# Gathering most of the expert rows inside the experts' block of the last layer

## The diff under test

In the last layer the routing makes two lists out of the one of row numbers. `early` keeps the rows of experts 0 to 29 and moves the others' numbers beyond the bound, `slot` keeps those of the last two experts (and of further blocks) and moves the rest beyond it; rows beyond the bound are skipped. Within the experts' block GpSimd issues eight gathers with `early`, into the third gate and up slots, once the first 30 experts are used and stored and the last down weight is there. In `combine` it issues eight more with `slot` into the same buffers. The weights' scope is closed after `combine`, the output tile lies in the third down slot, the constant for the root (`eps`) is set as VectorE's first instruction, and the load of the norm's vector no longer waits for the first gather.

```diff
+LATE = 2
+SLOT_ROWS = BLOCKS * CAP
+SKIP = 2 * NONE
@@ routing, vector
         V.tensor_scalar(r.tok[:, 0:NB], lps, float(NONE), limit[:, 0:1], ALU.add, ALU.min).then_inc(listed, 1)
+        if parted is not None:
+            link(V.tensor_scalar(row, blk, float(E - LATE), float(SKIP), ALU.is_ge, ALU.mult))
+            link(V.tensor_scalar(blk, blk, float(E - LATE), float(SKIP), ALU.is_lt, ALU.mult))
+            link(V.tensor_copy(raw[:, 0:2 * T], r.slot[:, 0:2 * T]))
+            V.tensor_tensor(r.early[:, 0:2 * T], row, raw[:, 0:2 * T], ALU.add).then_inc(parted, 1)
+            V.tensor_tensor(r.slot[:, 0:2 * T], blk, raw[:, 0:2 * T], ALU.add).then_inc(parted, 1)
+            dve.wait_ge(parted, 2)
@@ ExpertWeights.place_rest
+        if self.layer == 1:
+            T = NT - CT
+            space = [self.buf[kind, SLOTS - 1][:].rearrange("p a b -> p (a b)") for kind in "gu"]
+            parts = [half[:, i * DM:(i + 1) * DM] for half in space for i in range(PIECE // DM)]
+            self.got = [self.scope.sem(f"got{i}") for i in range(T)]
+            self.ahead = [(parts[n], self.got[n % T]) for n in range(2 * T)]
@@ experts, gpsimd, behind the last expert's own gather
+            if w.ahead:
+                last = E - LATE - 1
+                pool.wait_ge(parted, 2)
+                pool.wait_ge(gu_used, last + 1)
+                pool.wait_ge(d_used, last + 1)
+                for q in range(S):
+                    pool.wait_ge(y_free[q], 16 * (len(range(q, last + 1, S)) + 1))
+                pool.wait_ge(w.d_ready[(E - 1) % S], 16 * ((E - 1) // S + 1))
+                for n, (y_rows, got) in enumerate(w.ahead):
+                    nc.gpsimd.indirect_dma_start(y_rows, None, c.ys[:, :], bass.IndirectOffsetOnAxis(r.early[:, n:n + 1], 0),
+                                                 bounds_check=SLOT_ROWS - 1, oob_is_err=False).then_inc(got, 16)
             more.gpsimd(pool)
@@ combine
-        y = [[s.sb(f"y{b}{k}", [P, DM]) for k in range(2)] for b in range(YB)]
+        y = [[w.ahead[k * T + t][0] for k in range(2)] for t in range(T)]
...
-            sp.wait_ge(got[0], 32)
             norm.load(sp)
...
-            for t in range(T + 1):
-                if t < T:
-                    if t >= YB:
-                        pool.wait_ge(x_done, t - YB + 1)
-                    for k in range(2):
-                        nc.gpsimd.indirect_dma_start(y[t % YB][k][:], None, c.ys[:, :],
-                                                     bass.IndirectOffsetOnAxis(r.slot[:, k * T + t:k * T + t + 1], 0)
-                                                     ).then_inc(got[t % YB], 16)
+            for t in range(T):
+                pool.wait_ge(got[t], 32)
+                for k in range(2):
+                    nc.gpsimd.indirect_dma_start(y[t][k], None, c.ys[:, :],
+                                                 bass.IndirectOffsetOnAxis(r.slot[:, k * T + t:k * T + t + 1], 0),
+                                                 bounds_check=SLOT_ROWS - 1, oob_is_err=False).then_inc(got[t], 16)
...
-                    act.wait_ge(got[t % YB], 32 * (t // YB + 1))
+                    act.wait_ge(got[t], 64)
...
@@ combine, vector
+            V.memset(norm.eps[:], EPS).then_inc(norm.eps_set, 1)
             dve.wait_ge(exp_done, 2)
...
                 if t == 1:
-                    norm.prepare(dve)
+                    dve.wait_ge(norm.g_ready, 16)
@@ moe_rows, FinalNorm, backbone
     experts(nc, c, a, layer, t0, r, w)
-    w.close()
...
-        self.o = s.sb("o", [P, self.T, DM])
+        self.o = out
...
         moe_rows(nc, c, a, 1, CT, r, ew)
-        combine(nc, c, a, 1, CT, r)
+        combine(nc, c, a, 1, CT, r, ew)
+        ew.close()
```

More of the change, by code:

```diff
@@ L1761, in __init__, with routing @@
         self.gpsimd, self.tensor, self.vector, self.listed = gpsimd, tensor, vector, listed
-def routing(nc, c, layer, t0, r, s, take, take_low, banks):
+LATE = 2
+SLOT_ROWS = BLOCKS * CAP
+SKIP = 2 * NONE
+def routing(nc, c, layer, t0, r, s, take, take_low, banks, parted):
     T = NT - t0
@@ L1929, in __init__ @@
         self.buf = {}
+        self.ahead = []
         self.gu_ready = [self.scope.sem(f"gu_ready{i}") for i in range(SLOTS)]
@@ L2117, in experts @@
         yps = [s.ps(f"yps{i}", [P, 512]) for i in range(2)]
+        parted = s.sem("parted") if w.ahead else None
         route = routing(nc, c, layer, t0, r, s, carve(space[:, S * DM:]), carve(y_space[:]),
-                        (gps, ups, hps[:].rearrange("p k n -> p (k n)"), yps[1][:]))
+                        (gps, ups, hps[:].rearrange("p k n -> p (k n)"), yps[1][:]), parted)
         x_ready = [s.sem(f"x_ready{i}") for i in range(S)]
@@ L2479, in _, with combine @@
             more.vector(dve)
-def combine(nc, c, a, layer, t0, r, prefetch=None):
+def combine(nc, c, a, layer, t0, r, w):
     T = NT - t0
     with Scope(nc, f"comb{layer}") as s:
-        YB = 3
-        y = [[s.sb(f"y{b}{k}", [P, DM]) for k in range(2)] for b in range(YB)]
-        got = [s.sem(f"got{b}") for b in range(YB)]
+        y = [[w.ahead[k * T + t][0] for k in range(2)] for t in range(T)]
+        got = w.got
         weighed, x_done, chain = s.sem("weighed"), s.sem("x_done"), s.sem("chain")
@@ L2494, in combine @@
         exp_done, w_done = s.sem("exp_done"), s.sem("w_done")
-        tile_done = lambda eng, t: eng.wait_ge(x_done, t + 1)
-        norm = FinalNorm(nc, c, a, s, t0, tile_done)
+        norm = FinalNorm(nc, c, a, s, t0, lambda eng, t: eng.wait_ge(x_done, t + 1), w.buf["d", SLOTS - 1])
         block = s.block()
@@ L2501, in _ @@
             load_gates(sp, c, gate, gate_ready, layer, 1, 1 if t0 else 2)
-            sp.wait_ge(got[0], 32)
             norm.load(sp)
-            if prefetch:
-                prefetch(sp)
             norm.store(sp)
@@ L2527, in _ @@
             act.wait_ge(w_done, 1)
-            for t in range(T + 2):
+            for t in range(T + 1):
                 if t < T:
-                    act.wait_ge(got[t % YB], 32 * (t // YB + 1))
-                    nc.scalar.mul(y[t % YB][0][:], y[t % YB][0][:], r.w[:, 0, t:t + 1]).then_inc(weighed, 1)
-                if 1 <= t <= T:
+                    act.wait_ge(got[t], 64)
+                    nc.scalar.mul(y[t][0], y[t][0], r.w[:, 0, t:t + 1]).then_inc(weighed, 1)
+                if t >= 1:
                     norm.square(act, t - 1)
-                if t >= 2:
-                    norm.first_half(act, t - 2)
-                    norm.second_half(act, t - 2, nc.scalar.copy)
         @block.vector
@@ L2550, in _ @@
             dve.wait_ge(gate_ready, 16 if t0 else 32)
-            for t in range(T + 2):
+            for t in range(T + 1):
                 if t < T:
                     st = 1 if t0 + t < CT else 0
-                    y0, y1 = y[t % YB]
+                    y0, y1 = y[t]
                     dve.wait_ge(weighed, t + 1)
-                    link(V.scalar_tensor_tensor(out=y0[:], in0=y1[:], scalar=r.w[:, 1, t:t + 1], in1=y0[:],
+                    link(V.scalar_tensor_tensor(out=y0, in0=y1, scalar=r.w[:, 1, t:t + 1], in1=y0,
                                                 op0=ALU.mult, op1=ALU.add))
-                    link(V.tensor_tensor(y0[:], y0[:], gate[:, st, :], ALU.mult))
-                    V.tensor_tensor(c.X[:, t0 + t, :], c.X[:, t0 + t, :], y0[:], ALU.add).then_inc(x_done, 1)
+                    link(V.tensor_tensor(y0, y0, gate[:, st, :], ALU.mult))
+                    V.tensor_tensor(c.X[:, t0 + t, :], c.X[:, t0 + t, :], y0, ALU.add).then_inc(x_done, 1)
                 if t == 1:
-                    norm.prepare(dve)
-                if 1 <= t <= T:
+                    dve.wait_ge(norm.g_ready, 16)
+                if t >= 1:
                     norm.scale(dve, link, t - 1)
[L2565 to L2568, removed]
 def combine_into_mla(nc, c, a, r, m):
@@ L2759, in routed @@
     r.slot = s.sb("slot", [P, 2 * NT], I32)
+    r.early = s.sb("early", [P, 2 * (NT - CT)], I32)
     r.tok = s.sb("tok", [P, E + 2 * NT], I32)
@@ L2780, with __init__ @@
 class FinalNorm(RowNorm):
-    def __init__(self, nc, c, a, s, t0, x_ready):
+    def __init__(self, nc, c, a, s, t0, x_ready, out):
         super().__init__(nc, c, a, s, t0, x_ready, s.sb)
-        self.o = s.sb("o", [P, self.T, DM])
+        self.o = out
         self.o_done, self.stored = s.sem("o_done"), s.sem("stored")
@@ L2796, in store @@
         sp.wait_ge(self.stored, 16 * self.T)
-    def prepare(self, dve):
-        self.nc.vector.memset(self.eps[:], EPS).then_inc(self.eps_set, 1)
-        dve.wait_ge(self.g_ready, 16)
     def scale(self, dve, link, t):
@@ L2806, in scale @@
                                             op0=ALU.mult, op1=ALU.mult).then_inc(self.o_done, 1)
[L2808 to L2814, removed]
 def backbone(nc, a, out):
```

## The computation

```python
def hier_moe(h, group_w, group_b, expert_w, expert_b, w_gate, w_up, w_down):
    group_p = jax.nn.softmax(hf @ group_w + group_b, axis=-1)
    g_top, g_sel = lax.top_k(group_p, 1)
    ...
    top_p, top_i = lax.top_k(e_p, MOE_TOPK)          # 2 of 8 in the group
    top_p = top_p / jnp.sum(top_p, axis=-1, keepdims=True)
    weights = (g_top * top_p).reshape(-1)
    ...
    def expert_block(args):
        xb, e = args
        return (jax.nn.silu(xb @ w_gate[e]) * (xb @ w_up[e])) @ w_down[e]
    ...
    y = jnp.zeros((t_count, d), jnp.float32).at[row_tok].add(yb * row_w[:, None])
# after the last layer: x = x + gate * y;  out = rmsnorm(x, final_norm_g)
```

## Where the time went without the edit

| What | us |
|---|---|
| median of 3 runs | 2028.37 |
| lowest, highest | 2025.05, 2028.44 |
| the profiled execution's own time | 2031.82 |
| its span in the profile | 2029.8 |
| last down matmul of the experts starts, in the profile | 1982.25 |
| first instruction of the combining stage | 1989.07 |
| last VectorE operation starts | 2024.57 |

### One profiled run, no edit

The page is one execution under the profiler, slowest core; times in us unless marked ns, Lnnn a source line. Parts: engine busy times, 40 slices in busy tenths (PEclk is TensorE's granted clock), DMA queues, the critical chain, the costliest instruction groups (busy, mean ns, idle before and its releaser), DMA issues. The chain is left out here.

```text
span 2029.8 us, 26375 instructions
## 1 busy us (share of the span) xinstructions
PE 1703.5 (84%) x9024; PEld 873.7 (43%) x9025; DVE 756.1 (37%) x1243; ACT 439.2 (22%) x842; POOL 285.2 (14%) x396
## 2 busy tenths in 40 slices
PE   5999998998899799996639999999978799755560
PEld 3454445645444344443327455555544344332230
DVE  3788785544111111111143347774332111111115
ACT  3104553110011101111133135553101101101012
POOL 1013632111101000001031320000111001000001
PEclk8999999998899899998769999999988899877775
DMA  9875755516599999999962010003279999999984
GB/s 371 328 303 209 257 186 218 189 43 255 196 359 405 417 421 416 416 417 412 413 227 90 1 61 34 1 1 133 109 294 407 414 414 415 415 416 422 419 372 151
DMA packets 99607, 559.61 MB, mean 276 GB/s; under 512 B 17189, under 2 KB 37377, under 8 KB 59977
## 3 DMA queue, kind: packets, MB, share of 16 engines
q1 hardware_dynamic: 86288, 521.34, 64.2%
q0 software_dynamic: 7744, 20.98, 3.0%
q10 hardware_dynamic: 5496, 16.26, 2.1%
HBM read 522.88 MB, written 40.91 MB: 278 GB/s over the span
## 5 line engine op out<-in xcount | busy, mean ns | idle before, releaser
L2281 PE MATMUL exp_gps<-moew_wg,all_hT 128*32 128x256 f32 x832 | 135.1, 496 | 102.7 <-DMA moew_wu<-in_moe_w_up 95.1
L625 PE MATMUL abp_ps<-home_pieces,all_hT 128*128 128x512 f32 x384 | 168.8, 596 | 0.0
L2287 PE MATMUL exp_gps<-moew_wg,all_hT 128*64 128x512 f32 (+1 forms) x272 | 138.5, 645 | 29.0 <-DMA moew_wu<-in_moe_w_up 23.5
L2436 DVE TENSOR_TENSOR all_hT<-all_hT,exp_ups 64x512 f32<-64x512 f32 (+1 forms) x30 | 20.7, 690 | 367.5 <-ACT all_hT L2372 367.5
L2288 PE MATMUL exp_ups<-moew_wu,all_hT 128*64 128x512 f32 (+1 forms) x272 | 137.6, 642 | 0.0
L2281 PE MATMUL exp_ups<-moew_wu,all_hT 128*32 128x256 f32 x832 | 135.0, 496 | 0.0
L2281 PEld LDWEIGHTS exp_gps<-moew_wg,all_hT 128*32 128x32 f32 x832 | 59.5, 141 | 164.5 <-issue 149.0
L2287 PE MATMUL exp_gps<-home_pieces,all_hT 128*128 128x512 f32 (+1 forms) x208 | 108.3, 633 | 18.9 <-DMA home_pieces<-in_moe_w_up 17.7
L2434 DVE TENSOR_TENSOR all_hT<-all_hT,exp_ups 64x256 f32<-64x256 f32 x34 | 14.4, 424 | 287.5 <-ACT all_hT L2370 287.5
L625 PEld LDWEIGHTS abp_ps<-home_pieces,all_hT 128*128 128x128 f32 x384 | 71.7, 190 | 96.9 <-issue 95.4
L2240 POOL COPY exp_idx<-all_tok 128x1 int32 (+1 forms) x58 | 10.4, 179 | 704.5 <-DVEq L2425 704.5
(11 more groups left out here) (465 smaller groups left out, 3031.7 us busy)
## 6 DMA issues: line engine op xcount, KB each, us to landing
moew_wg<-in_moe_w_gate SPq DMA_DIRECT2D x43, 2048.0 KB
moew_wu<-in_moe_w_up SPq DMA_DIRECT2D x43, 2048.0 KB
moew_wd<-in_moe_w_down SPq DMA_DIRECT2D x43, 2048.0 KB, 39.7
home_pieces<-in_moe_w_gate SPq DMA_DIRECT2D x21, 2048.0 KB
home_pieces<-in_moe_w_up SPq DMA_DIRECT2D x21, 2048.0 KB
home_pieces<-in_moe_w_down SPq DMA_DIRECT2D x21, 2048.0 KB
all_X<-in_ada_w SPq DMA_DIRECT2D x30, 1024.0 KB, 7.2
home_pieces<-in_ada_w SPq DMA_DIRECT2D x17, 1024.0 KB, 13.9
```

The lines of the kernel that those rows point to most:

```text
L625: last = nc.tensor.matmul(ps[i % RB][:], hT[:, kk, what * P:(what + 1) * P], w[n % S][:, kk, :], start=(kk == 0), stop=(kk == KD - 1))
L2281: last = nc.tensor.matmul(bank[lo + j * Q:lo + (j + 1) * Q, 0:HC], x[:, k, 0:Q], wt[:, k, j * HC:(j + 1) * HC], start=(k == 0), stop=(k == ...
L2287: nc.tensor.matmul(gps[0:rows, :], x[:, k, 0:rows], w.g[q][:, k, :], start=(k == 0), stop=(k == KD - 1))
L2436: nc.vector.tensor_tensor(h[at:at + rows, :], sg[at:at + rows, :], ups[at:at + rows, :], ALU.mult).then_inc(h_done, 1)
```

## Expected

The prediction took latency, not bandwidth, to bound the kernel here. Weighing 1.6 us later less 2.9 us for the hole gave -1.3 us, so about 2027.0 us, with a range of 2022.8 to 2030.4.

## Timing with the edit

The edit hardly moved the run time (+0.28%).

| What | before | changed |
|---|---|---|
| median of 20 runs, us | 2026.47 | 2033.15 |
| lowest, highest, us | 2021.31, 2030.97 | 2028.52, 2039.05 |
| ratio to before (95% interval) | 1 | 1.0028 (1.0020 to 1.0036) |
| span of the profiled execution, us | 2029.8 | 2027.7 |

What follows compares the result with a forecast made beforehand.

Steps and rivals of the forecast that it cites:

- I estimate 1.5 us for closing one scope instead of two: End of the experts' block: 1.5 us from GpSimd's last early gather, near 1992.4, to the combining stage, near 1993.9.
- latency, not bandwidth: The tail after the experts' weight stream: what bounds the kernel here was claimed to be latency, not bandwidth.
- The early gathers did wait for the last down weight: Experts' block: eight early gathers start near 1982.3, at 1.27 us each, and are done near 1992.4.
- VectorE's wait for the root: Combining stage: setting the constant first removes VectorE's hole of 2.91 us, taking 2.9 us off the path.
- The five small operations of the routing: Routing: five extra small VectorE operations hide behind the first gather.
- the landing of the gathers issued there: Combining stage: the first two gathers, moving few rows, land in 2 us where full ones took 5.2 us.
- The way to the other side: Block closing 2.4 us, skipped rows 5.2 us: weighing near 2002.9, time 2031.2 us; slower by over 0.2% had chance 0.10.

## Review

### Why the prediction was wrong

The forecast was 2027.0 us, no difference that matters: a gain of 2.9 us, because VectorE no longer waits for a constant that is set late, and a loss of 1.6 us, because the first weighing starts later. The kernel became 0.28% slower (1.0020 to 1.0036), about 5.7 us. Starts of the stage are counted from the start of the last down matmul.

**The main cause.** The experts' block cannot close before GpSimd has drained, and its drain waits until the eight early gathers' rows have landed, not only until they are issued. In the changed kernel GpSimd had issued the last one at 10.2 us, its drain lasted for 6.6 us more, and the combining stage began at 17.8 us instead of 6.8 us. With the early gathers and the split of the list taken out, and all else as in the change, the stage began at 6.1 us and the kernel took 2024.53 us beside 2027.86 us for the kernel before: the early gathers cost 9.4 us of tail (from the last down matmul to the end) and turned a gain of 3.2 us into a loss of 6.1 us.

**The step that failed** is "I estimate 1.5 us for closing one scope instead of two", counted from the end of GpSimd's last issue. It took 7.6 us: 6.6 us of drain, and 1.0 us for the closing proper. The forecast took an issued gather for a finished one. That the drain follows the landing and not the number of gathers was shown by two runs of eight early gathers each: with lists that skip every row they landed after 2.1 us instead of 6.1 us, and the drain ended 3.3 us behind the last issue; with GpSimd's wait for the last down weight taken out, so that the gathers ran beside the last weights, they landed after 10.0 us, and the drain ended 10.9 us behind it. The forecast's "latency, not bandwidth" did not hold for this step either: while the rows landed the DMA engines were busy for 0.95 to 0.99 of the time. This one term is 6.1 us off, of the 7.4 us between the forecast change of -1.3 us and the +6.1 us of the traces; the rest is in the small misses below. The trace of the kernel before could have told it: the last gather of the same block landed 7.4 us after its issue began, and GpSimd's drain there lasted for 8.2 us.

**What held.** The early gathers did wait for the last down weight, and GpSimd spent 10.1 us on their issue (eight, 1.3 us from one to the next), as reckoned. VectorE's wait for the root was worth 2.9 us in the forecast, and 3.0 us when the constant was set first in the kernel before and nothing else was changed (2024.73 us beside 2027.86 us). The five small operations of the routing stayed hidden: GpSimd's first gather of the experts' rows starts 2.05 us behind the token list in the changed kernel and 2.03 us in the kernel before.

**Small misses.** From the start of the combining stage to the first weighing the forecast had 4.9 us, and it took 5.6 us: the landing of the gathers issued there, which move few rows, was taken as 2 us and was 2.6 us (issued by 1994.82, weighed from 1997.42). A scope that is closed after the last block instead of before it does not vanish: the last VectorE operation starts 5.9 us ahead of the end, and 5.2 us in the kernel before (5.7 to 5.9 us in the four kernels that close the scope there, 5.2 us in the two that do not), so of the 3.0 us on VectorE the end sees 2.4 us.

**The way to the other side** that the forecast named (2031.2 us) was that closing the block takes 2.4 us and that skipped rows cost as much as full ones. It had the right place, the block's closing, but 7.6 us were spent there, and a wrong second half: skipped rows do land sooner than full ones (2.6 us and 5.2 us behind the second issue).

**The balance.** Stage start +11.0 us, from there to the first weighing -2.5 us (5.6 against 8.1), from there to the end -2.4 us: +6.1 us in the traces, 5.7 us measured.

### What to carry to other kernels

Work that is moved ahead of a block's end is hidden only if it is finished when the other engines get there; for a gather by GpSimd that is its landing (6.1 us here), not its issue (0.99 us), since GpSimd's drain at the end holds every engine. Splitting a gather by a list of skipped rows saves the moving of rows but not the issue: sixteen issues at 1.3 us stand where eight stood. When a gap has no busy row in it, look at the sequencer's instructions of the line where the block ends: the drain of 12.2 us stands there, and in the kernel before one of 8.2 us stood there already.

### What the runs showed that was not expected

GpSimd's drain at the end of the experts' block lasted for 8.9 us (lists that skip every row), 12.2 us (the change) and 16.7 us (gathers started sooner), and ended 1.7 to 2.2 us after the last gather's landing; in the kernel before, 1.4 us after it. At the end of the combining stage it follows the last landing more closely. With the early gathers taken out, the last full gather there landed at 1994.95 and the drain ended at 1995.32 (line 73):

```profile
L73 POOLq DRAIN  x1: 11939/11939/11939, 1983.4 to 1983.4; - x1
```

These 0.4 us are the same in the changed kernel (2005.17 and 2005.55). Why it is more at the experts' block is not shown.

And a row that is skipped still makes a packet in the queue. These are the queue of GpSimd's DMAs from the last down matmul to the start of the combining stage (packets, MB, share of the DMA engines' time), in the changed kernel and with lists that skip every row:

```profile
q0 software_dynamic: 1152, 4.04, 60.8%
```

```profile
q0 software_dynamic: 1152, 0.00, 3.4%
```

The number of packets is the same, 144 for each gather, with 4.04 MB and with none; an issue took 0.99 us in both, and gathers that moved nothing took 2.1 to 2.6 us to land.
